# Hymba layer on eight cores: feed-forward weight slots in another order

## The chip, the cores and the metric

The kernel runs on the 8 cores of one Trainium2 chip, all of them with the same program. The metric is the device time of the slowest core in microseconds (us): the median of 3 runs before the change is 674.27 us (674.21 to 674.37).

## What is computed

One decoder layer on 512 tokens of width 2048: RMS norm, one projection, gated linear attention beside sliding-window attention, an output projection, and then the feed-forward, which is all that the change touches. All tensors are float32.

```
gte  = x @ w_gate                       # 2048 -> 5632
conv = conv_b + sum(conv_w[tap] * shifted(gte, 2 - tap))   # causal, width 3, per channel
h    = silu(conv) * (x @ w_up)
y    = RMSNorm(residual + h @ w_down)   # 5632 -> 2048
```

## The kernel before

**Who does what.** Each core owns 64 of the 512 tokens and computes them in full, so each core reads all weights, some 200 MB. For the convolution a core also computes the gate rows of the two tokens ahead of its own, 66 rows in all (`Q`).

**Slots.** The weights come as a list of 188 slots (`NSLOT`) of 128 x 2048 float32, 1 MB each, numbered w. A slot holds four tiles c of 128 x 512. The last 132 slots, from 56 (`W_FFN`), are the feed-forward: its 5632 columns are cut into 11 blocks b of 512 (`FB`), and each block has 4 gate slots, 4 up slots and 4 down slots. The list `FFN` (L59) gives their order: gate 0, up 0, then for each block gate b, down b-1, up b, and at the end gate 10 (slots 172 to 175), up 10 (176 to 179), down 9 (180 to 183), down 10 (184 to 187). A period is thus 12 slots: four gates, four downs, four ups.

**Two kinds of slot.** Gate slots are *direct* (`DIRECT`, L88): TensorE reads the float32 tile as it was loaded (L1393), four matmuls a slot. Up and down slots are *split*: ScalarE copies the slot to `whi` in fp32r (`split_hi`, L685), VectorE writes the rest to `wlo` (`split_lo`, L958), and TensorE does eight matmuls with the two halves (L1403 up, L1411 down). There are three buffer pairs for split slots. The planner (`PLACE`, `FREE_AFTER`, `SPLIT_AT`, L91 to L123) puts the split of a slot at the place in each engine's program where the slot that used its buffer before is done, at most 8 pieces ahead.

**Loads.** SP issues all loads in the order of the slots (loop at L504) into a ring of 12 places in the feed-forward (`HOLDS`, L134; raw_own0 to 4, sums, decay, scored, late0 and 1, gated, mixed). It waits for each place in turn: for a direct slot until TensorE has used it, for a split slot until its low half is written. A place that is free behind one that is not must wait.

**Small steps.** Each engine's program is one list in order of slots, and no instruction passes the one ahead of it. When gate b has ended, ScalarE copies its rows out (`ffn_rows`, L831), TensorE turns them (`turn_gate`, L1508), VectorE scales them (`gate_columns`, L1176), ScalarE and VectorE do the convolution (`conv_start` L841, `conv_taps` L1186), ScalarE the SiLU (`conv_silu`, L848), GpSimd scales it (`silu_scale`, L638). When up b has ended, its rows go out (L833) and are turned (`turn_up`, L1522), and then `hidden` (L1199), `hidden_hi` (L852) and `hidden_lo` (L1203) make the left operand of down b. TensorE waits for `hidden_lo` at the first slot of down b (L1407). Each such step is tied to a slot, counted from the start of the group that follows.

## Time and profile before

| What | Value |
|---|---|
| Median of 3 runs | 674.27 us |
| The profiled execution's own time | 675.03 us |
| Its span, slowest core (core 2) | 673.2 us |
| Spans of the 8 cores | 666.5 to 673.2 us |
| TensorE matmul busy | 598.1 us, 89% |
| VectorE busy | 389.5 us, 58% |
| ScalarE busy | 344.8 us, 51% |
| GpSimd busy | 103.3 us, 15% |
| Read from HBM | 201.00 MB, mean 299 GB/s |

The span runs from the first to the last instruction of the core; 1.8 us of the execution lie outside it. Ends of matmuls are modelled, so the time from the start of one to the start of the next tells more than the duration of one. A load's issue is an instruction of SP; its data land later.

### The profile page before, as it was taken

The page shows a single profiled execution, that of the slowest core. Times are in us where ns is not written, and L with a number is a line of the kernel's source. Part 1 is how long each engine was busy: PE and PEld are TensorE (multiplying, and loading weights), DVE is VectorE, ACT ScalarE, POOL GpSimd, SP SyncE. Part 2 cuts the span into 40 slices and gives each one's busy share as a digit, 9 for nine tenths or more (in the row PEclk, how much of TensorE's full clock was granted, in tenths as well). Part 3 has the DMA queues.
Part 4 walks back from the last instruction along what each step waited for, and adds up shares of the span by engine and source line. Part 5 has one row for each costly group of instructions (what it writes and reads, how often), then busy time and mean ns, then how long its engine had stood idle before and what let it go on. Part 6 is the DMA issues. An engine that isn't in the chain of part 4 may idle for free.

```text
span 673.2 us, 6554 instructions; the slowest of 8 cores (666.5 to 673.2 us)
## 1 busy us (share of the span) xinstructions
PE 598.1 (89%) x2488; PEld 360.8 (54%) x2488; DVE 389.5 (58%) x449; ACT 344.8 (51%) x399; POOL 103.3 (15%) x78
## 2 busy tenths in 40 slices
PE   3999999999999899999988889797979788797964
PEld 2788733347997564445454545454543535354543
DVE  1896314043788788257556472837374845637485
ACT  2852062153788766347364554535353636455375
POOL 1672116710001003111001010101010100101012
PEclk9999999999999999999999989998999999999998
DMA  8946389979998999899999999999999999999931
GB/s 202 336 153 225 110 295 299 300 265 330 341 316 294 346 305 329 267 320 339 344 348 342 324 348 341 346 347 324 330 350 346 349 335 328 349 341 349 341 116 32
DMA packets 28864, 201.96 MB, mean 300 GB/s; under 512 B 3294, under 2 KB 3550, under 8 KB 4894
## 3 DMA queue, kind: packets, MB, share of 16 engines
q1 hardware_dynamic: 28496, 200.07, 87.9%
q0 software_dynamic: 256, 1.20, 1.1%
q8 instruction: 20, 0.33, 0.2%
q10 hardware_dynamic: 80, 0.26, 0.2%
q14 instruction: 12, 0.10, 0.1%
HBM read 201.00 MB, written 0.52 MB: 299 GB/s over the span
## 4 chain that ended last, share of the span: by engine, by line
PE 57%; DMA 15%; ACT 10%; issue 8%; DVE 8%; POOL 1%; SPq 1%; POOLq 0%; ACTq 0%; DVEq 0%
PE ps L1393 20%; DMA raw_sums<-ws 13%; ACT whi L685 5%; PE ps L1292 5%; PE ps L1293 5%; PE ps L1294 5%; PE ps L1341 4%; PE ps L1353 4%; DVE wlo L958 3%; PE ps L1403 3%; PE ps L1411 2%; PE ps L1347 2%; DMA raw_own<-ws 2%; DVE conv L1186 2%; ACT whi_extra L685 1%
## 5 line engine op out<-in xcount | busy, mean ns | idle before, releaser
L958 DVE TENSOR_TENSOR wlo<-raw_own,whi 128x2048 fp32r<-128x2048 f32 (+2 forms) x64 | 105.2, 1656 | 91.1 <-ACT whi L685 91.0
L685 ACT ACTIVATE whi<-raw_own 128x2048 fp32r<-128x2048 f32 (+2 forms) x64 | 87.3, 1375 | 53.0 <-PE ps L1294 23.4
L638 POOL TENSOR_TENSOR silu<-silu,rstd_bcast 128x256 f32<-128x256 f32 x11 | 24.2, 2199 | 351.8 <-ACT silu L848 317.2
L1403 PE MATMUL ps<-whi,ub 128*128 128x512 f32 x116 | 50.0, 431 | 23.3 <-DVE wlo L958 23.3
L958 DVE TENSOR_TENSOR wlo_extra<-raw_own,whi_extra 128x2048 fp32r<-128x2048 f32 (+1 forms) x17 | 36.7, 2163 | 48.8 <-ACT whi_extra L685 48.8
L1411 PE MATMUL ps<-whi,hiddenT 128*128 128x512 f32 x120 | 52.1, 434 | 6.6 <-DVE wlo L958 4.1
L1411 PE MATMUL ps<-wlo,hiddenT 128*128 128x512 f32 x120 | 47.8, 398 | 0.0
L1393 PE MATMUL ps<-raw_own,query_rows 128*66 128x512 f32 x104 | 46.9, 592 | 0.0
L1403 PE MATMUL ps<-wlo,ub 128*128 128x512 f32 x116 | 46.9, 404 | 0.0
L1292 PE MATMUL ps<-uT_hi,whi 128*128 128x512 f32 (+1 forms) x96 | 35.2, 367 | 11.5 <-DVE wlo L958 11.5
L831 ACT ACTIVATE gate_rows<-ps 66x512 f32<-66x512 f32 x11 | 6.5, 593 | 75.8 <-PE ps L1393 75.8
L1403 PEld LDWEIGHTS ps<-whi,ub 128*128 128x128 f32 x116 | 22.3, 192 | 38.7 <-DVE wlo L958 33.5
L685 ACT ACTIVATE whi_extra<-raw_own 128x2048 fp32r<-128x2048 f32 (+1 forms) x17 | 30.7, 1813 | 17.8 <-DMA raw_own<-ws 11.7
L958 DVE TENSOR_TENSOR wlo<-raw_late,whi 128x2048 fp32r<-128x2048 f32 x15 | 34.3, 2289 | 8.3 <-ACT whi L685 8.3
L1393 PE MATMUL ps<-raw_scored,query_rows 128*66 128x512 f32 x80 | 36.0, 593 | 0.0
L1393 PE MATMUL ps<-raw_gated,query_rows 128*66 128x512 f32 x80 | 36.0, 593 | 0.0
L1393 PE MATMUL ps<-raw_mixed,query_rows 128*66 128x512 f32 x80 | 36.0, 593 | 0.0
L1403 PE MATMUL ps<-whi_extra,ub 128*128 128x512 f32 x60 | 26.0, 433 | 11.0 <-DVE wlo_extra L958 11.0
L1293 PE MATMUL ps<-uT_hi,wlo 128*128 128x512 f32 (+1 forms) x96 | 34.9, 363 | 0.0
L1294 PE MATMUL ps<-uT_lo,whi 128*128 128x512 f32 (+1 forms) x96 | 34.9, 363 | 0.0
L1411 PEld LDWEIGHTS ps<-whi,hiddenT 128*128 128x128 f32 x120 | 23.1, 193 | 17.3 <-DVE wlo L958 10.5
L958 DVE TENSOR_TENSOR wlo<-raw_decay,whi 128x2048 fp32r<-128x2048 f32 (+1 forms) x12 | 26.9, 2238 | 8.7 <-ACT whi L685 8.1
(283 smaller groups left out, 1254.8 us busy)
## 6 DMA issues: line engine op xcount, KB each, us to landing
raw_own<-ws SPq DMA_DIRECT2D x84, 1024.0 KB, 16.3
raw_late<-ws SPq DMA_DIRECT2D x24, 1024.0 KB, 20.0
raw_decay<-ws SPq DMA_DIRECT2D x14, 1024.0 KB, 18.7
raw_sums<-ws SPq DMA_DIRECT2D x13, 1024.0 KB, 18.8
raw_scored<-ws SPq DMA_DIRECT2D x13, 1024.0 KB, 14.8
raw_gated<-ws SPq DMA_DIRECT2D x12, 1024.0 KB, 15.4
raw_mixed<-ws SPq DMA_DIRECT2D x10, 1024.0 KB, 15.1
raw_early<-ws SPq DMA_DIRECT2D x5, 1024.0 KB, 6.8
```

The costliest lines, as they stand in the source:

```text
L638: pool.tensor_tensor(sg[:, :, :], sg[:, :, :], rB2[:, 0:OWN].rearrange("p (o t) -> p o t", o=1) .broadcast_to([P, 4, OWN]), ALU.mult).then ...
L685: act.activation(piece(whi, p), piece(raw, p), ACT.Copy).then_inc(hi_done, 1)
L958: dve.tensor_tensor(piece(wlo, p), piece(raw, p), piece(whi, p).bitcast(F32), ALU.subtract).then_inc(lo_done, 1)
L1186: ins = dve.scalar_tensor_tensor(out=cv[:, f, :], in0=gt[:, f, tap:tap + OWN], scalar=par[:, col:col + 1], in1=cv[:, f, :], op0=ALU.mult, ...
L1292: pe.matmul(dst, a[0], b[0], start=first, stop=False, skip_group_check=True)
L1293: pe.matmul(dst, a[1], b[0], start=False, stop=False, skip_group_check=True)
L1294: return pe.matmul(dst, a[0], b[1], start=False, stop=last, skip_group_check=True)
L1341: ins = pe.matmul(ps[7 - g][0:Q, :], uf[:, kt, :], unsplit(w, c), start=kt == 0, stop=kt == KT - 1, skip_group_check=True)
L1353: ins = pe.matmul(ps[5 - g][0:Q, :], uf[:, kt, :], unsplit(w, c), start=kt == 0, stop=kt == KT - 1, skip_group_check=True)
L1393: ins = pe.matmul(ps[0][0:Q, :], uf[:, kt, :], unsplit(w, c), start=first, stop=last, skip_group_check=True)
L1403: ins = pe.matmul(ps[1][:, :], ub[:, kt, :], part, start=first and n == 0, stop=last and n == 1, skip_group_check=True)
L1411: ins = pe.matmul(ps[4 + j][:, :], hT[:, b % 2, c, :], part, start=b == 0 and c == 0 and n == 0, stop=b == FB - 1 and c == QC - 1 and n == ...
```

## The change

The order of the feed-forward slots is given slot by slot. Block 0 alternates gate and up. Blocks 1 to 9 run gate, up, gate, up, gate, down, up, down, gate, down, up, down, where the downs are those of the block before. The last block runs gate, up, gate, gate, up, gate, up, up, then down 9 four times, and down 10 four times. So in slots 172 to 187 the gates are 172, 174, 175 and 177, the ups 173, 176, 178 and 179, and 180 to 187 are what they were. `DIRECT` still holds the gate slots and no others, so ScalarE and VectorE split the same 88 slots as before.

The small steps are now tied to the slot at which their group ends (`ended`): rows out one slot after it; gate columns two after; the convolution three after; SiLU and its scale four after; hidden and its high half three after the end of up, its low half four after. The turns on TensorE stand at the end of the slot that follows the group's last one. The host lays the weights out in the new order.

```diff
--- before.py
+++ after.py
@@ -56,11 +56,19 @@
 
 
 W_GK, W_SM, W_SQ, W_GQ, W_GG, W_XT, W_GV, W_WO, W_FFN = 0, 4, 8, 16, 20, 28, 32, 40, 56
-FFN = [("gate", 0), ("up", 0)]
-for _b in range(1, FB - 1):
-    FFN += [("gate", _b), ("down", _b - 1), ("up", _b)]
-FFN += [("gate", FB - 1), ("up", FB - 1), ("down", FB - 2), ("down", FB - 1)]
-NSLOT = W_FFN + 4 * len(FFN)
+
+
+FFN = []
+for _b in range(FB):
+    _kinds = ("gate up gate up gate up gate up" if _b == 0 else
+              "gate up gate gate up gate up up down down down down" if _b == FB - 1 else
+              "gate up gate up gate down up down gate down up down").split()
+    for _i, _kind in enumerate(_kinds):
+        FFN.append((_kind, _b - (_kind == "down"), _kinds[:_i].count(_kind)))
+FFN += [("down", FB - 1, _j) for _j in range(4)]
+NSLOT = W_FFN + len(FFN)
+LAST_OF = {(_kind, _b): W_FFN + _i for _i, (_kind, _b, _j) in enumerate(FFN) if _j == 3}
+ENDS = {_w: _what for _what, _w in LAST_OF.items()}
 
 
 
@@ -85,7 +93,7 @@
 
 
 
-DIRECT = {W_FFN + 4 * _g + _j for _g, (_kind, _b) in enumerate(FFN) for _j in range(4) if _kind == "gate"}
+DIRECT = {W_FFN + _i for _i, (_kind, _b, _j) in enumerate(FFN) if _kind == "gate"}
 DIRECT |= {*range(W_SQ, W_XT)}
 B_EARLY, B_KEYS, B_LATE = 2, 3, 4
 PLACE, FREE_AFTER = [], []
@@ -458,12 +466,16 @@
 
     def ffn_at(w):
 
-        g, j = (w - W_FFN) // 4, (w - W_FFN) % 4
-        return FFN[g], j, FFN[g - 1] if g else None
+        return FFN[w - W_FFN]
+
+    def ended(w, kind):
+
+        done, b = ENDS.get(w, (None, None))
+        return b if done == kind else None
 
     def slots_done(kind, b):
 
-        return W_FFN + 4 * (FFN.index((kind, b)) + 1)
+        return LAST_OF[kind, b] + 1
 
     block = ctx.enter_context(nc.Block())
 
@@ -641,10 +653,8 @@
 
         for s in range(4 * W_XT, 4 * NSLOT):
             w, c = s // 4, s % 4
-            if w >= W_FFN + 8 and c == 0 and ffn_at(w)[1] == 0:
-                kind, b = FFN[(w - W_FFN) // 4 - 2]
-                if kind == "gate":
-                    silu_scale(b)
+            if c == 0 and ended(w - 4, "gate") is not None:
+                silu_scale(ended(w - 4, "gate"))
             for g in range(2):
                 if s == S_GATED[g]:
                     gla_rstd(g)
@@ -861,12 +871,9 @@
 
         for s in range(4 * NSLOT):
             w, c = s // 4, s % 4
-            if w >= W_FFN + 4:
-                _, j, (kind, b) = ffn_at(w)
-                if j == 0 and c == 0 and kind != "down":
-                    ffn_rows(kind, b)
-                if j == 2 and c == 0 and kind == "up":
-                    hidden_hi(b)
+            for kind in ("gate", "up"):
+                if c == 0 and ended(w - 1, kind) is not None:
+                    ffn_rows(kind, ended(w - 1, kind))
             for g in range(2):
                 if s == S_MIXS[g] + 1:
                     mix_swa_hi(g)
@@ -922,14 +929,12 @@
                 if s == 4 * (W_FFN - 2 + n):
                     u2_split_hi(n)
                     h_square(n)
-            if w >= W_FFN + 4 and c == 0:
-                _, j, (kind, b) = ffn_at(w)
-                if j == 2 and kind == "gate":
-                    conv_start(b)
-                if j == 0 and w >= W_FFN + 8:
-                    kind, b = FFN[(w - W_FFN) // 4 - 2]
-                    if kind == "gate":
-                        conv_silu(b)
+            if c == 0 and ended(w - 3, "gate") is not None:
+                conv_start(ended(w - 3, "gate"))
+            if c == 0 and ended(w - 4, "gate") is not None:
+                conv_silu(ended(w - 4, "gate"))
+            if c == 0 and ended(w - 3, "up") is not None:
+                hidden_hi(ended(w - 3, "up"))
 
 
         for n in range(4):
@@ -1260,16 +1265,14 @@
                     swa_den(i)
                 if s == S_PV[i]:
                     swa_out(i)
-            if w >= W_FFN + 4 and c == 0:
-                _, j, (kind, b) = ffn_at(w)
-                if kind == "gate" and j == 1:
-                    gate_columns(b)
-                if kind == "gate" and j == 3:
-                    conv_taps(b)
-                if kind == "up" and j == 1:
-                    hidden(b)
-                if kind == "up" and j == 2:
-                    hidden_lo(b)
+            if c == 0 and ended(w - 2, "gate") is not None:
+                gate_columns(ended(w - 2, "gate"))
+            if c == 0 and ended(w - 3, "gate") is not None:
+                conv_taps(ended(w - 3, "gate"))
+            if c == 0 and ended(w - 3, "up") is not None:
+                hidden(ended(w - 3, "up"))
+            if c == 0 and ended(w - 4, "up") is not None:
+                hidden_lo(ended(w - 4, "up"))
 
         for n in range(4):
             col = slice(NW * n, NW * n + NW)
@@ -1382,7 +1385,7 @@
                     ins = three(ps[n][0:Q, :], (mixT[:, kt, 0, :], mixT[:, kt, 1, :]), weight(w, c),
                                 m == 0 and c == 0, m == 3 and c == QC - 1)
                 else:
-                    (kind, b), j, _ = ffn_at(w)
+                    kind, b, j = ffn_at(w)
                     first, last = j == 0 and c == 0, j == 3 and c == QC - 1
                     if kind == "gate":
                         kt = QC * j + c
@@ -1567,15 +1570,14 @@
                     turn_h(n)
             if s == 4 * W_FFN + 13:
                 spread_rstd2()
-            if w >= W_FFN + 4 and c == QC - 1:
-                _, j, (kind, b) = ffn_at(w)
-                if ffn_at(w)[0] == ("down", 0):
+            if w >= W_FFN and c == QC - 1:
+                kind, b, j = ffn_at(w)
+                if kind == "down" and b == 0:
                     add_residual(j)
-                if j == 0:
-                    if kind == "gate":
-                        turn_gate(b)
-                    elif kind == "up":
-                        turn_up(b)
+                if ended(w - 1, "gate") is not None:
+                    turn_gate(ended(w - 1, "gate"))
+                if ended(w - 1, "up") is not None:
+                    turn_up(ended(w - 1, "up"))
 
         for w in range(NSLOT):
             slot(w)
@@ -1606,11 +1608,10 @@
     for m in range(4):
         slots += [by_group[n][m] for n in range(4)]
     downs = [column_slots(w_down, NW * n, NW) for n in range(4)]
-    for kind, b in FFN:
-        if kind == "down":
-            slots += [downs[n][b] for n in range(4)]
-        else:
-            slots += column_slots(w_gate if kind == "gate" else w_up, NW * b, NW)
+    blocks = {"gate": [column_slots(w_gate, NW * b, NW) for b in range(FB)],
+              "up": [column_slots(w_up, NW * b, NW) for b in range(FB)]}
+    for kind, b, j in FFN:
+        slots.append(downs[j][b] if kind == "down" else blocks[kind][b][j])
     ws = _np.stack(slots)
     narrow = _np.concatenate([w_in[:, C_SK:C_SK + KVH * HD], w_in[:, C_SV:C_SV + KVH * HD]], axis=1)
     wa = _np.ascontiguousarray(w_in[:, C_GA:C_GA + RANK].reshape(KT, P, RANK).transpose(1, 0, 2)).reshape(P, KT * RANK)
```

## Rows read from the trace of the kernel before

**Rows 1.** The page, slices of the span: TensorE busy, DMA busy, GB/s moved.

```profile
PE   3999999999999899999988889797979788797964
...
DMA  8946389979998999899999999999999999999931
GB/s 202 336 153 225 110 295 299 300 265 330 341 316 294 346 305 329 267 320 339 344 348 342 324 348 341 346 347 324 330 350 346 349 335 328 349 341 349 341 116 32
```

**Rows 2.** Windows of one block: us, then busy per engine, PEclk, DMA share, GB/s.

```profile
323.90:359.50 35.60, 30.99 (x110) 17.22 (x109) 21.16 (x21) 18.23 (x16) 2.20 (x1) 1.00 1.00 345
542.00:579.00 37.00, 30.63 (x108) 16.97 (x107) 21.34 (x20) 18.01 (x17) 2.20 (x1) 1.00 0.99 336
```

**Rows 3.** Windows of 10 us at the start of the feed-forward, same columns.

```profile
260.00:270.00 10.00, 9.22 (x39) 4.32 (x37) 8.86 (x8) 6.90 (x12) 6.97 (x3) 1.00 0.85 308
270.00:280.00 10.00, 10.00 (x28) 3.63 (x27) 0.94 (x5) 1.35 (x4) 1.62 (x3) 1.00 0.82 265
280.00:290.00 10.00, 9.58 (x41) 6.42 (x40) 5.36 (x5) 7.84 (x10) 0.00 (x0) 1.00 0.97 286
290.00:300.00 10.00, 10.00 (x31) 3.91 (x30) 6.54 (x12) 3.90 (x4) 2.19 (x1) 1.00 1.00 326
```

**Rows 4.** Timeline of SP: start, us, queue, line, transfer issued, count.

```profile
259.01 0.45 SPq L541 DMA_DIRECT2D raw_mixed<-ws  x1
269.20 0.33 SPq L541 DMA_DIRECT2D raw_own<-ws  x1
272.63 0.33 SPq L541 DMA_DIRECT2D raw_sums<-ws  x1
276.06 4.41 SPq L541 DMA_DIRECT2D raw_own<-ws  x3
280.52 1.18 SPq L541 DMA_DIRECT2D raw_late<-ws  x2
```

**Rows 5.** Timeline, 614 to 625 us; in brackets idle before and its releaser.

```profile
614.42 1.92 ACT L685 ACTIVATE whi_extra<-raw_own 128x2048 fp32r<-128x2048 f32 x1 [3.50 <-DMA raw_own<-ws]
...
617.74 1.91 ACT L685 ACTIVATE whi<-raw_sums 128x2048 fp32r<-128x2048 f32 x1 [1.40 <-DMA raw_sums<-ws]
...
619.55 0.58 ACT L833 ACTIVATE up_rows<-ps 128x512 f32<-128x512 f32 x1
...
620.18 1.10 PE L1522 MATMUL ps<-consts,up_rows 128*128 128x64 f32 x8 [0.97 <-ACT up_rows L833]
```

**Rows 6.** Timeline of the last slots, 631 to 669 us, same columns.

```profile
631.63 0.59 ACT L831 ACTIVATE gate_rows<-ps 66x512 f32<-66x512 f32 x1 [6.18 <-PE ps L1393]
...
633.55 1.92 ACT L685 ACTIVATE whi_extra<-raw_own 128x2048 fp32r<-128x2048 f32 x1 [1.33 <-PE ps L1403]
...
635.50 2.29 DVE L958 TENSOR_TENSOR wlo_extra<-raw_own,whi_extra 128x2048 fp32r<-128x2048 f32 x1 [9.59 <-ACT whi_extra L685]
...
654.49 0.42 DVE L1203 TENSOR_TENSOR hiddenT<-hidden,hiddenT 128x256 fp32r<-128x256 f32 x1
...
655.05 0.77 PE L1411 MATMUL ps<-whi,hiddenT 128*128 128x512 f32 x1 [2.44 <-DVE hiddenT L1203]
...
658.36 0.40 PE L1411 MATMUL ps<-whi_extra,hiddenT 128*128 128x512 f32 x1
...
660.21 0.39 PE L1411 MATMUL ps<-whi,hiddenT 128*128 128x512 f32 x1
...
663.61 0.39 PE L1411 MATMUL ps<-wlo,hiddenT 128*128 128x512 f32 x1
...
668.68 0.53 SPq L543 DMA_DIRECT2D y<-h  x1
```

**Rows 7.** Tile raw_own, 628 to 650 us: its one transfer there, issue to landing.

```profile
DMA to landing us min/median/max: 17.8/17.8/17.8
```

**Rows 8.** Window at a low granted clock, columns as in rows 2.

```profile
655.00:658.00 3.00, 2.95 (x7) 2.40 (x8) 3.00 (x3) 1.91 (x3) 0.00 (x0) 0.50 0.02 5
```

**Rows 9.** Chain of waits, 583 to 640 us: start, us, what, count.

```profile
621.29 10.30 PE ps L1393 x24
```

## The prediction

> **What bounds the kernel now.** I read the slices of the page first [rows 1]: from the twentieth slice or so to the last but two the DMA engines are busy all the time at about 340 GB/s, while TensorE falls to seven or eight tenths. Then one block at a time by windows [rows 2]: an early block takes 35.6 us, a late one 37.0, the DMA share is 1.00 and 0.99, and TensorE is busy 31.0 and 30.6 us of it. Twelve loads in 37.0 us are 3.08 us a load. So the middle of the feed-forward goes at the pace of the loads; early blocks went a little faster than that because they ate up what the ring of 12 places had in store. No order of slots changes the bytes. What can change is only what lies outside the saturated stretch: a gap in the loads ahead of it, and the work left after the last load has landed.
>
> The gap: in the windows at the start [rows 3] the DMA share falls to 0.85 and 0.82, and the rate stays under 344 GB/s until 300 us. Against 344 the four windows lack 36, 79, 58 and 18 GB/s, which is 5.6 us of loading.
>
> The end: the last load is issued at 628.88 us as the one transfer of that tile, and lands 17.8 us later [rows 7], at 646.7. The last matmul starts at 663.61 [rows 6], ends some 0.2 us later, and the final norm takes up to the span's end, 673.2: 9.4 us. So 17.1 us of feed-forward work stand behind the last landing. That is much: slots 182 to 187 were not begun.
>
> Why so much: each engine runs its list in order. ScalarE's split of slot 177 starts at 617.74, released by its load, and the rows of up 9 (slots 168 to 171), long complete, are copied out behind it, at 619.55 [rows 5]. TensorE waits for them (0.97 us ahead of the turn at 620.18), with gate slots 173 to 175 behind that turn. So TensorE was held at the end of slot 172 by the landing of slot 177. The order of before puts the splits of two more slots ahead of the small steps, because over a run of four gates the three buffers reach six slots on. Then come three gates, 10.30 us [rows 9], 3.43 each, all of them slower than the 3.08 of a load, so TensorE falls back further, and from 631 us on twelve split slots stand in a row.
>
> **The change part by part.** Durations are those of the profiled execution. Nothing is added or removed: 88 splits, the same matmuls, the same 132 loads, the same small steps. A gate slot costs TensorE 3.43 us [rows 9]; a split slot 1.85 (660.21 less 658.36 [rows 6]); both turns together about 1.5 (the turn of up 1.10 [rows 5]; that of gate I take as half of it, its four transposes being half as many operations). A block is 4 x 3.43 + 8 x 1.85 + 1.5 = 30 us. That leaves 7 us of the 37, so alternating alone gains nothing there, and a stall of up to 7 us per block costs nothing. It costs what it is if the loads stop being the limit.
>
> *First part, slots 56 to 63.* SP frees places in order. Before, after the issue at 259.01 it had to wait for gate 56 (269.20), gate 57 (272.63) and gates 58 and on (276.06 and the two that follow it) [rows 4]: one load per 3.43 us, each with idle DMA engines beside it. After, slot 57 is an up slot whose low half is written long before, so its place is free together with that of 56; the next two come after a gate and an up slot, 3.43 + 1.85 = 5.3 us later, and so on: two loads per 5.3 us, 2.65 each, faster than 3.08. The loads then stay saturated from 269.2 on. By about 280 us both orders have freed as many places, so nothing later is lost. Of the 5.6 us, about 1.0 (the window 260 to 270) lies ahead of this and stays. Of the other 4.6 I take 3.0 us, since the rate of before took until 300 to recover although SP had issued two more at 280.52; the bounds are 0 and 4.6. The wait of TensorE for the spread of the second norm moves from the fourth gate slot to slot 59, about 275 us, and its inputs came at 272.6, so it is covered; were that cover gone, it costs that difference, 2 us, within the bounds.
>
> *Middle.* The steps for hidden b end three slots ahead of the first slot of down b, as before. Down 0 moves nearest (slot 69): its four small steps after slot 63 have gates 64, 66 and 68 over them, 10.3 us, beside 3.7 of two ups. I cost it at nothing, up to 1 us for one block if that cover fails, and the 7 us per block take it back.
>
> *Last part.* I lay it out on the landings of before and take off the 3.0 after. Slot 173 is now the split that stands ahead of the rows of up 9 on ScalarE, not slot 177: four landings of 3.08 earlier, 617.74 - 12.3 = 605.4, split to 607.3, rows 607.9, turn 609.0. TensorE starts slot 172 there. Slots 172 to 177 are four gates and two ups, 17.4 us: gate 10 ends at 626.4, not 631.6, though it ends two slots later in the order. (Slot 176 lands at 614.42, halves written by 618.7, in time.) Its rows go out behind ScalarE's high split of slot 180, which lands at 617.74 + 3 x 3.08 = 627.0; with the high split of 179 ahead of it that one runs 627.8 to 629.7. From here VectorE decides. Before, it worked from 635.50 to 654.49 [rows 6], almost without pause, on six low splits of 2.29 or more, the gate columns, the taps and hidden, and then wrote the low half that TensorE waited for: 19.0 us. Its start had waited for ScalarE's split at 633.55, and that one for TensorE to free a buffer. After, there are six low splits again (180 to 185) and the same steps, because the low half moves behind slot 185's split where it stood behind 184's. The start is at 630.6: the high split of 180 is done at 629.7, and the low half of hidden 9 comes first. So 630.6 + 19.0 = 649.6 where 654.49 stood: 4.9 us earlier. From there to the end I leave everything as it was: 0.56 to the first matmul of down 10 and 8.9 us for its four slots [rows 6]. The first of them ran at a granted clock of 0.50 [rows 8], the level of 1.2 GHz, after 2.44 us of idle TensorE; after, the idle is longer, so it will be low again. Bounds for this part: 1.5 us (one further split in VectorE's chain costs 2.3, and ScalarE may be late) to 8 us (VectorE starts at 627).
>
> **Sum.** 4.9 + 3.0 = 7.9 us. The profiled execution was 675.03, its span 673.2 and 1.8 outside it, and it lies 0.76 over the median of 674.27. 675.03 - 7.9 = 667.1; less 0.76 gives **666.4 us**. Its own range is 662 to 671.
>
> **Rivals.**
> - *The loads alone decide, nothing outside moves.* If the early gap is only moved and the small steps at the end hold the same place behind the landings, the time stays at 674.3, within 0.2% (1.3 us, about what can be told from no change). For it: DMA share 1.00 for 340 us [rows 2]. Against: 17.1 us behind the last landing. By the Trainium skill ("Perfetto Trace Analysis", Roofline) a core's share of HBM is 358 GB/s, and a kernel near that is memory-bound; the trace agrees with 345 GB/s in a block, and by that rule alone the order would be worth nothing. Chance 0.09.
> - *The chain at the end starts later (slower).* Gate 10 now ends with slot 177, not 175. If TensorE is as far behind the loads as before, slot 172 ending at 620.2, five more slots (three gates, two ups, 14.0 us) end at 635.3, 3.7 us after the 631.6 of before; rows, columns, taps, SiLU and hidden all start that much later, and with nothing won in the first part the time is 678. It decides from the point where slot 172 starts later than 614.2 (631.6 less 17.4), 5.2 us after my 609.0. Against: the landing of slot 173, not 177, is what holds it. Chance 0.06.
> - *TensorE's clock falls between gates.* A slot at 1.2 GHz took 3.31 us against 1.85 [rows 6], and its stretch was at 0.50 [rows 8]. A gate would take 6.9. With all gates low, a block is 30 + 13.7 = 44 us, 7 over the loads, and ten blocks give 740. With one fall in the last block it is 1.5 to 3.4 us, in my range. Against: TensorE's busy share per block stays as it is and the long idle stretches become shorter. The Trainium skill ("Perfetto Trace Analysis", Matmul Optimizations) wants matmuls back to back in batches, and the change breaks up batches of four gates; blocks of before show 1.00 with a fifth of their time idle [rows 2]. Chance of the large loss 0.03.
> - *The low half is not what decides at the end.* If VectorE keeps up with the loads, the last split follows its landing: 643.7, then 1.0 + 1.2 + 1.2 us of half splits and 0.9 of matmuls, 648.0 against 663.8; the time is 659. Against: six low splits of 2.29 and the small steps fill VectorE. Chance 0.12.
> - *The change doesn't do what it says.* The planner might place splits so that buffers are used otherwise; the order of buffers stays round robin over three, as I read it off the code. Its time would be that of the first rival. Chance 0.02.
>
> **How the numbers follow.** Forecast 0.68; the rivals 0.09, 0.06, 0.03, 0.12, 0.02. Slower by over 0.2%: 0.06 + 0.03 + 0.01 of the first = 0.10. Within 0.2%: 0.09. Faster: 0.81. The range reaches from just under half way to the fast rival to the upper bound of mine: 660 to 672; it leaves out the fast rival's lower part and the cases at 674 and above.
>
> **What would show it.** In the changed profile: SP issues two loads at once at 269.2 and the DMA share in 270 to 290 is over 0.95; the last landing falls from 646.7 to about 643.7; the turn of up 9 comes near 606 rather than 620.2; the low half of hidden 10 is written at about 646.6 rather than 654.5; 3 of TensorE's gate matmuls still fill 2.6 us. Wrong would be: idle DMA engines between 300 and 640 us, gates at the low clock, or a wait of TensorE at the first slot of down 10 that ends later than 652.

## The result, and the profile after

| | before | after |
|---|---|---|
| median, us | 674.24 | 671.15 |
| executions, lowest and highest | 20, 672.42 to 676.76 | 20, 669.62 to 712.65 |
| ratio of after to before [95%] | | 0.996 [0.9949, 0.9971] |
| profiled execution, us | 675.03 | 670.36 |
| its span, slowest core | 673.2 (core 2) | 668.6 (core 6) |

The change gains 3.1 us where 7.9 were forecast. Executions in which the cores of one die ran some per cent longer at a lower granted clock, such as the one of 712.65 us, are left out of the ratios and of the medians that stand beside the experiments.

The slices of the page of after answer to [rows 1]:

```profile
PE   3999999999999899999999969999899989989854
...
PEclk9999999999999999999999997888788888979877
DMA  8945388989999999899999999999999999999941
GB/s 222 333 158 209 125 291 289 307 278 322 333 320 301 328 310 346 287 331 345 344 345 344 325 338 349 343 343 334 338 345 342 347 339 333 342 344 344 311 166 32
```

TensorE's share no longer sinks to seven tenths in the middle, but its clock row falls to sevens and eights, and the DMA rows are as before: nines, some 340 GB/s. The 38th slice, near 620 us, carries 311 GB/s at a full share, where before had 341. That is the mark of a step that was missed.

To see where the time went I took the landings of the weight tiles from the traces of all eight cores. Two of them cut the feed-forward well: slot 75 (the gap is over) and slot 187 (the last load). Means of eight cores, us:

| stretch | before | after | difference |
|---|---|---|---|
| start to landing of slot 67 | 268.9 | 268.2 | -0.7 |
| landing 67 to 75 (early gap) | 29.4 | 28.5 | -0.9 |
| landing 75 to 172 (middle) | 300.4 | 301.2 | +0.8 |
| landing 172 to 187 (last loads) | 45.7 | 47.5 | +1.8 |
| of it, landing 181 to 182 | 3.1 | 6.2 | +3.1 |
| landing 187 to the span's end (tail) | 25.1 | 21.1 | -4.0 |

The sum is -3.0 us. The first row lies ahead of every slot that the change moves; two programs differ there by as much as two cores do, and I count it to neither side.

**Early gap.** Windows of after, 10 us each, for [rows 3]:

```profile
260.00:270.00 10.00, 9.18 (x39) 4.79 (x38) 8.10 (x9) 6.78 (x12) 7.30 (x4) 1.00 0.76 275
270.00:280.00 10.00, 9.79 (x31) 4.62 (x30) 5.22 (x6) 3.62 (x2) 0.70 (x2) 1.00 0.94 333
280.00:290.00 10.00, 10.00 (x36) 4.83 (x35) 3.61 (x3) 4.90 (x4) 0.00 (x0) 1.00 1.01 324
290.00:300.00 10.00, 10.00 (x37) 5.47 (x37) 6.50 (x14) 6.80 (x9) 1.05 (x1) 1.00 1.00 332
```

and SP's timeline of after, for [rows 4]:

```profile
257.68 0.47 SPq L553 DMA_DIRECT2D raw_mixed<-ws  x1
267.89 0.33 SPq L553 DMA_DIRECT2D raw_own<-ws  x1
268.26 0.43 SPq L553 DMA_DIRECT2D raw_sums<-ws  x1
273.16 6.30 SPq L553 DMA_DIRECT2D raw_own<-ws  x3
```

SP issues in pairs, 5.3 us apart, as forecast. But it still issues nothing from 257.7 to 267.9, and the dip now lies in 260 to 270 (0.76, 275 GB/s). After it the share is full and the rate is still 324 and 332, not 344.

The rows of before are those of core 2, the ones of after those of core 6. The same core in before is the fairer comparison:

```profile
260.00:270.00 10.00, 9.60 (x32) 3.86 (x33) 6.68 (x9) 5.00 (x11) 6.09 (x4) 1.00 0.86 307
270.00:280.00 10.00, 10.00 (x37) 5.29 (x36) 0.23 (x1) 2.25 (x2) 0.00 (x0) 1.00 0.76 248
```

With 329 and 340 GB/s in the next two windows, core 6 of before lacks 4.4 us of loading against 344 GB/s, not the 5.6 of core 2. After lacks 3.3 us. The difference is 1.1 us, close to the 0.9 of the landings.

**Middle.** Windows of one block and of a piece of it, for [rows 2]:

```profile
323.90:359.50 35.60, 35.60 (x128) 20.51 (x126) 23.84 (x24) 19.36 (x19) 4.66 (x2) 1.00 1.00 344
440.00:450.00 10.00, 10.00 (x32) 6.11 (x31) 6.56 (x3) 6.34 (x4) 0.00 (x0) 0.81 1.00 342
542.00:579.00 37.00, 34.75 (x112) 20.42 (x112) 20.91 (x20) 17.84 (x16) 2.46 (x1) 0.85 1.00 336
```

TensorE is busy 34.75 us of the late block where it was busy 30.63, at a granted clock of 0.85. The loads move at the same 336 GB/s.

**Last part.** Timeline of ScalarE, TensorE, VectorE and POOL (GpSimd) in after, in one order of time, for [rows 5] and [rows 6]:

```profile
601.88 1.92 ACT L695 ACTIVATE whi_extra<-raw_scored 128x2048 fp32r<-128x2048 f32 x1 [1.71 <-DMA raw_scored<-ws]
603.70 0.57 ACT L843 ACTIVATE up_rows<-ps 128x512 f32<-128x512 f32 x1
605.17 1.00 PE L1525 MATMUL ps<-consts,up_rows 128*128 128x64 f32 x8
619.99 3.59 PE L1396 MATMUL ps<-raw_sums,query_rows 128*66 128x512 f32 x8
622.57 0.61 POOL L674 DMA_DIRECT2D fgain<-final_norm  x1 [0.30 <-POOL silu L650]
626.74 0.57 ACT L841 ACTIVATE gate_rows<-ps 66x512 f32<-66x512 f32 x1
634.02 1.92 ACT L695 ACTIVATE whi_extra<-raw_late 128x2048 fp32r<-128x2048 f32 x1 [2.09 <-DMA raw_late<-ws]
635.97 2.29 DVE L963 TENSOR_TENSOR wlo_extra<-raw_late,whi_extra 128x2048 fp32r<-128x2048 f32 x1 [3.46 <-ACT whi_extra L695]
639.87 2.29 DVE L963 TENSOR_TENSOR wlo<-raw_decay,whi 128x2048 fp32r<-128x2048 f32 x1
640.49 4.52 POOL L650 TENSOR_TENSOR silu<-silu,rstd_bcast 128x256 f32<-128x256 f32 x1 [17.31 <-ACT silu L858]
642.07 2.35 DVE L963 TENSOR_TENSOR wlo<-raw_own,whi 128x1024 fp32r<-128x1024 f32 x2
645.10 0.42 DVE L1204 TENSOR_TENSOR hidden<-silu,ps 128x256 f32<-128x256 f32 x1 [0.67 <-issue]
649.23 0.42 DVE L1208 TENSOR_TENSOR hiddenT<-hidden,hiddenT 128x256 fp32r<-128x256 f32 x1
649.79 0.77 PE L1414 MATMUL ps<-whi,hiddenT 128*128 128x512 f32 x1 [5.44 <-DVE hiddenT L1208]
659.31 0.39 PE L1414 MATMUL ps<-wlo,hiddenT 128*128 128x512 f32 x1
```

The rows of up 9 are copied out at 603.70 where before had 619.55, behind the split of slot 173 as laid out; gate 10 ends at 623.6 (its last slot runs from 619.99) where 631.6 stood, and its rows are copied out at 626.74; the low half of hidden 10 is written at 649.23 where 654.49 stood. Core 2 of before is late in everything, though: slot 172 landed there at 602.3, at 598.7 on the mean of its eight cores, and on core 6 of after at 599.0 (mean 597.9). On the mean of eight cores the low half of hidden 10 comes 3.9 us earlier, at 647.1 and not 651.0. And one line here belongs to no step of the prediction: POOL's load of the final norm's gain at 622.57. It is one transfer of 512 KB. Its tile's row in after, and then the DMA queues of core 6 from 618 to 636 us:

```profile
DMA to landing us min/median/max: 11.7/11.7/11.7
```
```profile
q1 hardware_dynamic: 710, 5.17, 87.7%
q0 software_dynamic: 80, 0.52, 12.1%
```

In before the same line is issued by POOL at 648.59, two microseconds after all weights have landed on that core, and lands in 5.0:

```profile
646.09 2.20 POOL L638 TENSOR_TENSOR silu<-silu,rstd_bcast 128x256 f32<-128x256 f32 x1 [34.63 <-PE ps L1411]
648.59 0.61 POOL L664 DMA_DIRECT2D fgain<-final_norm  x1 [0.29 <-POOL silu L638]
```

POOL's list has the gain load at slot 180. The scaling of SiLU of block 10 stood at slot 180 too, ahead of the load and so holding it until 648. In the new order gate 10 ends with slot 177, the scaling moves to slot 181, and the load is no longer behind it. It now runs against the last six weight loads: q0 takes 12.1% of the engines' time, slot 182 lands 6.2 us behind slot 181 on the mean (5.6 to 7.0 on the eight cores), and ScalarE's split of slot 182 waits for it until 634.02. The last transfer, issued at 615.85, lands 31.1 us later, at 646.9:

```profile
DMA to landing us min/median/max: 31.1/31.1/31.1
```

### The profile page after: what moved, and what is told of

It is laid out like the page before. It is cut to its first block, busy times and chain, and to the rows that moved or that the text cites. A ratio compares the mean times of both kernels' runs of the same rounds, so it can differ in the third digit from the quotient of the medians.

```text
span 668.6 us, 6553 instructions; the slowest of 8 cores (664.9 to 668.6 us)
## 1 busy us (share of the span) xinstructions
PE 615.9 (92%) x2488; PEld 380.6 (57%) x2488; DVE 387.0 (58%) x449; ACT 343.6 (51%) x399; POOL 106.6 (16%) x78
## 4 chain that ended last, share of the span: by engine, by line
PE 56%; DMA 23%; DVE 7%; ACT 7%; issue 4%; POOL 2%; SPq 0%; POOLq 0%; ACTq 0%; DVEq 0%
DMA raw_sums<-ws 13%; PE ps L1396 12%; PE ps L1406 7%; PE ps L1414 6%; PE ps L1295 5%; PE ps L1297 5%; PE ps L1296 5%; DMA raw_late<-ws 5%; PE ps L1344 4%; PE ps L1356 4%; DVE wlo L963 4%; DMA raw_scored<-ws 4%; ACT whi L695 3%; PE ps L1350 2%; DMA raw_own<-ws 2%
## 5 line engine op out<-in xcount | busy, mean ns | idle before, releaser
L1396 PE MATMUL ps<-raw_own,query_rows 128*66 128x512 f32 x248 | 121.8, 637 | 0.0
L963 DVE TENSOR_TENSOR wlo<-raw_own,whi 128x1024 fp32r<-128x1024 f32 (+2 forms) x52 | 77.7, 1510 | 38.4 <-ACT whi L695 38.1
L695 ACT ACTIVATE whi<-raw_own 128x1024 fp32r<-128x1024 f32 (+2 forms) x52 | 63.9, 1247 | 37.8 <-PE ps L1297 21.2
L1396 PEld LDWEIGHTS ps<-raw_own,query_rows 128*66 128x66 f32 x248 | 35.4, 147 | 63.1 <-issue 60.2
L1406 PE MATMUL ps<-whi,ub 128*128 128x512 f32 x116 | 56.4, 486 | 0.0
L963 DVE TENSOR_TENSOR wlo<-raw_late,whi 128x2048 fp32r<-128x2048 f32 x15 | 34.3, 2290 | 19.9 <-ACT whi L695 19.9
L695 ACT ACTIVATE whi<-raw_late 128x2048 fp32r<-128x2048 f32 x15 | 28.6, 1913 | 27.4 <-PE ps L1414 21.5
L1414 PE MATMUL ps<-whi_extra,hiddenT 128*128 128x512 f32 x56 | 27.4, 490 | 8.9 <-DVE hiddenT L1208 6.4
L1414 PEld LDWEIGHTS ps<-wlo,hiddenT 128*128 128x128 f32 x120 | 25.2, 210 | 6.9 <-issue 2.2
L1406 PEld LDWEIGHTS ps<-wlo,ub 128*128 128x128 f32 x116 | 24.0, 207 | 8.7 <-issue 4.4
L963 DVE TENSOR_TENSOR wlo<-raw_scored,whi 128x2048 fp32r<-128x2048 f32 (+1 forms) x8 | 16.2, 2023 | 21.6 <-ACT whi L695 21.6
## 6 DMA issues: line engine op xcount, KB each, us to landing
raw_late<-ws SPq DMA_DIRECT2D x24, 1024.0 KB, 27.1
raw_decay<-ws SPq DMA_DIRECT2D x14, 1024.0 KB, 28.5
```

The costliest lines, as they stand in the source:

```text
L695: act.activation(piece(whi, p), piece(raw, p), ACT.Copy).then_inc(hi_done, 1)
L963: dve.tensor_tensor(piece(wlo, p), piece(raw, p), piece(whi, p).bitcast(F32), ALU.subtract).then_inc(lo_done, 1)
L1396: ins = pe.matmul(ps[0][0:Q, :], uf[:, kt, :], unsplit(w, c), start=first, stop=last, skip_group_check=True)
L1406: ins = pe.matmul(ps[1][:, :], ub[:, kt, :], part, start=first and n == 0, stop=last and n == 1, skip_group_check=True)
L1414: ins = pe.matmul(ps[4 + j][:, :], hT[:, b % 2, c, :], part, start=b == 0 and c == 0 and n == 0, stop=b == FB - 1 and c == QC - 1 and n == ...
```

## The experiments

The chips differ: the kernel before took 674.3 to 682.1 us beside these runs, so each is told by its ratio to the kernel before on its own chip, with the 95% interval, and by its stretches as in the table above. The stretches are those of one profiled execution; where several programs on one chip had the same middle, it differed by up to 1.4 us. Where the edit is shown against the changed kernel, "late gain" is the edit of the first one.

**Late gain.** POOL's load goes back behind the scaling:

```diff
-            if s == 4 * (NSLOT - 8):
+            if s == 4 * (NSLOT - 7):
```

> The changed kernel with one edit: GpSimd issues the 512 KB load of the final norm's gain at slot 181, behind the SiLU scale of block 10, not at slot 180, ahead of it. Theory A (this load, now issued at 622.57 us in the middle of the weight stream, holds up the last weight loads): the wait of 5.6 to 7.0 us between the landings of slots 181 and 182 goes back to about 3.1, the last landing comes 1.5 to 3 us earlier, and the time is 0.3 to 0.5% below that of the changed kernel, a ratio to before of 0.991 to 0.993. Rival B (the last landings are late because nine rather than five loads are in flight, or because TensorE's clock is at 0.81): the ratio stays at 0.996.

Measured: 0.9903 [0.9865, 0.9941]. Landing 181 to 182 takes 2.9 us, as in before (3.1), though the last loads as a whole took 47.0 in this profile. The changed kernel was not run on this chip, so the ratio can't be held against 0.996.

> The changed kernel itself, beside the others on one chip. Both theories: ratio to before near 0.996, the landing of slot 182 5.6 to 7.0 us after that of 181.

The changed kernel on another chip of this kind gave 0.9931 [0.9904, 0.9958], not the 0.996 that I expected, with 6.1 us from landing 181 to 182, at no clock of 0.81. Then the changed kernel and the late gain on one chip:

> The changed kernel, to be held against e11 on one chip in the same rounds. Theory A: slower than e11 by 2 to 3.5 us. Rival (the late landing of slot 182 is made up by the tail behind it): within 1 us of e11.

> e1 again (gain's load at slot 181), beside the changed kernel on one chip. Theory A: ratio to before 0.003 to 0.005 under that of the changed kernel. Rival: the two ratios within 0.0015.

Measured: 0.9929 [0.9904, 0.9955], median 670.2, for the changed kernel, 0.9913 [0.9877, 0.995], median 668.7, for the late gain. Landing 181 to 182 is 6.2 and 3.0 us, the last loads 48.2 and 46.0, the mean span 665.8 and 664.4, the tail 20.3 and 20.8. The queue's row of the late gain from 618 to 636 us has no q0 any more:

```profile
q1 hardware_dynamic: 860, 6.26, 99.7%
```

So the load costs the last landings 2.2 us here. On the chip of the 0.9931 the changed kernel's last loads took 47.8 us, and two programs with the late gain 46.2 and 46.4 (below): 1.4 to 1.6 us. A part comes back as a shorter tail: from the landing of slot 172 to the end the load costs 1.7 us. The time differs by 1.5 us in the medians and 1.1 by the ratios, with intervals that overlap. That the early load delays the last landings is shown; its price in the time of the changed kernel is not told apart from nothing, and by these numbers it is 1 to 2 us, less than the 2 to 3.5 that I had expected.

The change itself gained more on these two chips (0.9931 and 0.9929) than on the first (0.996), though no more than 4.8 us. What makes the chips differ is open.

**Early gain in the old kernel**, the converse:

```diff
-            if s == 4 * (NSLOT - 8):
+            if s == 4 * (NSLOT - 16):
```

> The kernel before with one edit: the load of the final norm's gain is issued at slot 172 (behind the SiLU scale of block 9, near 611 us), not at slot 180 behind that of block 10 (648.59 us). Theory A: it falls into the weight stream, one landing is some 3 us late, and the kernel before gets 1.5 to 3 us slower, ratio 1.002 to 1.005. Rival B: no change, 1.000.

Measured: 1.0034 [1.0008, 1.006], last loads 47.7 us (46.2 in the old order of the next run, on the same chip), the tail 27.6. Here the same load ahead of the last weights makes a kernel slower, by 0.34%. Landing 181 to 182 is not the late one (3.3 us): the load is issued at 618.8 on the slowest core and lands 11.0 us later, ahead of both.

**The changed kernel's code with the old order of slots:**

```diff
-FFN = []
-for _b in range(FB):
...
-FFN += [("down", FB - 1, _j) for _j in range(4)]
+FFN = [(_kind, _b, _j) for _kind, _b in
+       [("gate", 0), ("up", 0)] + [_g for _b in range(1, FB - 1) for _g in (("gate", _b), ("down", _b - 1), ("up", _b))] +
+       [("gate", FB - 1), ("up", FB - 1), ("down", FB - 2), ("down", FB - 1)] for _j in range(4)]
```

> The changed kernel's code with the order of slots of the kernel before (four gates, four downs, four ups): only the slots to which the small steps are tied differ from before. Theory A: the order is what moves the end, so this is within 0.2% of before (0.998 to 1.002); hidden moves one slot later, the SiLU one earlier. Rival: the places of the small steps make the gain, and the ratio is 0.996 or less.

Measured: 1.0019 [0.9991, 1.0048]. The other places of the small steps are worth nothing by themselves; the gain is the order's.

**Only the last block in the new order** (old order up to slot 171, late gain). Its edit is the list above, with the last block's sixteen slots as in the change.

> The order of before up to slot 171, the changed order in slots 172 to 187 alone, and the gain's load at slot 181. Theory A (the gain of the change is made by the start of the last block and lost to the gain's load; the alternation of blocks 0 to 9 brings 1 us at the start): ratio 0.992 to 0.995, TensorE's mean clock stays near 0.98. Rival (TensorE has to be close behind the loads when it enters the last block, which needs the alternation all along): 0.997 to 1.000. In the old order slot 171 is an up slot, so the rows of up 9 again stand behind a split further ahead, which speaks for the rival.

Measured: 0.9961 [0.9936, 0.9985], tail 24.7 us where the late gain has 19.9. The turn of up 9 ends 17.2 us after the landing of slot 172, where it is 6.8 us with the late gain and 19.6 in the old order throughout (means of eight cores, same chip). So TensorE has to be close behind the loads when the last block begins, and the alternation before it makes that so, though the blocks in the middle take no less time for it.

**Only the first two blocks in the new order**, then the old one:

> The changed code with the changed order in blocks 0 and 1 alone (slots 56 to 75); from block 2 on four gates, four downs, four ups, as before. Theory A: the landings of slots 67 and 75 are 28.4 us apart (29.4 before), the rest of the time is as before: ratio 0.997 to 1.000. Rival (the early alternation is the whole gain): 0.996 or less.

Measured: 0.9995 [0.9968, 1.0021]. Landing 67 to 75 takes 28.2 us (29.1 in the kernel before on this chip), the tail 26.0. The first part's own gain is within what these rounds can tell from nothing.

**An up slot first in block 0** (late gain too), so that the first places come free earlier:

```diff
-    _kinds = ("gate up gate up gate up gate up" if _b == 0 else
+    _kinds = ("up gate up gate up gate gate up" if _b == 0 else
```

> e1 with one edit: block 0 runs up, gate, up, gate, up, gate, gate, up, so slot 56, at which SP stood from 257.7 to 267.9 us, is an up slot whose place is free once its low half is written, near 261. Theory A (what is left of the early gap is this stand, ten us without an issue): the issue of the load after it comes near 261, the DMA share of 260 to 270 is over 0.9 rather than 0.76, the landing of slot 75 comes 1.5 to 3 us earlier, and the time falls by as much. Rival (the rate stays low there for another reason, since the share was 1.0 at 324 and 332 GB/s from 280 to 300 us): less than 1 us.

Measured: 0.9892 [0.9859, 0.9925]; landing 67 to 75 is 27.1 us, 28.2 in the changed kernel on the same chip and 27.9 with the late gain and the low half first (below). Windows of this run:

```profile
260.00:270.00 10.00, 8.83 (x38) 4.66 (x37) 9.09 (x9) 8.50 (x13) 7.30 (x4) 1.00 1.00 336
270.00:280.00 10.00, 10.00 (x33) 5.16 (x32) 4.56 (x6) 4.06 (x4) 2.79 (x2) 1.00 0.80 272
```

One load goes out at 261.77 and fills the window 260 to 270; the dip then comes ten microseconds later, so slot 75 lands 0.8 to 1.1 us earlier and not the 1.5 to 3 that I expected. The gain in time of this edit alone was not measured: no run with the late gain alone stood beside it. Both edits together gave 0.9892 where the changed kernel gave 0.9931 on this chip, with intervals that overlap.

**Fewer matmuls.** Late gain, and in blocks 1 to 9 the up slots leave out the product with the low half, so the output is not the reference's:

```diff
-                        for n, part in enumerate(weight(w, c)):
+                        halves = weight(w, c)[0:2 if b in (0, FB - 1) else 1]
+                        for n, part in enumerate(halves):
```

> e1 without the matmuls of the low half of the up weights in blocks 1 to 9 (they are left out; the splits stay): 3.7 us less TensorE work in a block of 37. Theory A (the middle goes by the loads, whatever TensorE's clock): the landings of slots 75 and 172 stay as far apart as in e1 (304.4 us), within 1.5. Rival B (TensorE at 0.81 or with spells at 0.50 is what holds the middle): they come closer by 3 us or more.

Measured in one execution: 673.98 beside 681.0, a quotient of 0.990, and landing 75 to 172 in 304.7 us against 305.4 of the changed kernel on the same chip. The late block:

```profile
542.00:579.00 37.00, 27.77 (x85) 15.39 (x83) 20.10 (x20) 16.46 (x14) 2.46 (x1) 0.82 1.00 337
```

The same window of the changed kernel on this chip:

```profile
542.00:579.00 37.00, 31.35 (x108) 18.94 (x107) 20.98 (x20) 17.59 (x16) 2.46 (x1) 0.91 1.00 334
```

TensorE is busy 3.6 us less in a block, at a lower clock (0.82 and 0.91), and the landings are no closer: the middle goes by the loads.

**The low half of hidden 10 first.** Late gain, and in the last block VectorE writes the low half right behind hidden, ahead of the split of slot 185:

```diff
-            if c == 0 and ended(w - 4, "up") is not None:
+            if c == 0 and ended(w - 4, "up") not in (None, FB - 1):
                 hidden_lo(ended(w - 4, "up"))
+            if c == 0 and ended(w - 3, "up") == FB - 1:
+                hidden_lo(FB - 1)
```

> e1 (gain's load at slot 181) with one edit: VectorE writes the low half of hidden 10 at slot 182, right behind hidden, and not at slot 183 behind the low split of slot 185. Theory A (the end is set by VectorE's list, in which that 2.3 us split and ScalarE's high split ahead of it stand before the low half TensorE waits for): TensorE's wait at the first slot of down 10 falls from 5.4 to about 2.2 us, and the time is 2 to 3.2 us (0.3 to 0.5%) below e1. Rival (TensorE only waits later, for the split of slot 185 or 187 which has moved behind): within 1 us of e1.

Measured: 0.9848 [0.9814, 0.9881], tail 17.1 us against 21.1 of the changed kernel and 21.4 of the up slot first on the same chip. Timeline of VectorE and TensorE in this run:

```profile
651.70 0.42 DVE L1204 TENSOR_TENSOR hidden<-silu,ps 128x256 f32<-128x256 f32 x1 [0.68 <-issue]
652.60 0.42 DVE L1208 TENSOR_TENSOR hiddenT<-hidden,hiddenT 128x256 fp32r<-128x256 f32 x1 [0.48 <-ACT hiddenT L862]
...
653.17 0.77 PE L1416 MATMUL ps<-whi,hiddenT 128*128 128x512 f32 x1 [1.44 <-DVE hiddenT L1208]
```

0.9 us lie between hidden and its low half where after has 4.13 (645.10 to 649.23), and TensorE waits 1.44 us instead of 5.44. Against the up slot first on the same chip, which has the late gain too, the medians differ by 3.2 us (671.4 and 674.6). So VectorE's list does set the end, and one step stood in it in the wrong place.

**The three edits together** (late gain, up slot first, low half first):

> The three edits together: gain's load at slot 181 (e1), low half of hidden 10 at slot 182 (e5), block 0 begun with an up slot (e8). Theory A: the parts are the early gap, the last landings and VectorE's list at the end, and they add: ratio 0.981 to 0.985. Rival (they overlap): no better than e5, 0.985 to 0.987.

Measured: 0.9823 [0.979, 0.9857], median 671.0 where the kernel before took 681.8; landing 67 to 75 is 27.1 us, the tail 17.5. It is faster than the kernel before, and its interval lies below those of the changed kernel on three other sets of runs. It isn't told apart from the low half first (0.9848).

> The kernel before, for a profile on the chip of the experiments. Both theories: slot 182 lands 3.1 us after slot 181, 25 us from the last landing to the end of the span.

The kernel before, once more as its own control: 679.35 in one execution, landing 181 to 182 in 3.0 us, last loads 45.9 and tail 25.7 us, close to the table.

**The gain load in mid stream**, issued by POOL at slot 100, then by SP in the weights' own queue ahead of the load of slot 112:

```diff
-            if s == 4 * (NSLOT - 8):
+            if s == 4 * (NSLOT - 88):
```

> e1 with the gain's load issued at slot 100, in the saturated middle, instead of slot 181. Theory A in its first form (512 KB more in the stream cost what they weigh at 344 GB/s): 1.5 us over e1, ratio 0.992 to 0.993. Theory A2 (the load's rows go to few DMA engines or come in between on them, and it costs the 3 us of one late landing; in the middle the ring takes that up, since only the sum of bytes per engine counts at the end): within 1 us of e1. If it costs 3 us or more also here, the load itself is dear wherever it stands.

```diff
+            if (kind, n) == ("w", NSLOT - 76):
+                slots_used(sp, W_FFN)
+                sp.dma_start(fgain[:, :], final_norm.partition_broadcast(OWN)).then_inc(fgain_loaded, 16)
             to = raw[RING[d]]
...
-            if s == 4 * (NSLOT - 8):
...
-                pool.dma_start(fgain[:, :], final_norm.partition_broadcast(OWN)).then_inc(fgain_loaded, 16)
```

> e1 with the gain's load issued by SP on the queue of the weights, ahead of the load of slot 112, near 370 to 380 us, and not by GpSimd. e10 had it from GpSimd in the middle, and its landings of slots 75 and 172 lay 308.2 us apart, not 304.4. Theory A3 (the price of 3 us and more is that of the second queue, which cuts in between the weight rows of all engines): here 305 to 306 us apart, that is the 1.5 us that 512 KB weigh at 344 GB/s. Rival (it is the shape of the load, 64 rows that go to few engines): 308 us here too.

Measured: 0.9931 [0.9895, 0.9968] on POOL's queue and 0.9964 [0.9937, 0.9991] on SP's, where the late gain in the same rounds had 0.9913. Landing 75 to 172 takes 308.2 us with the load on POOL's queue against 305.3 in the three edits together (same rounds), and 303.8 on SP's against 300.6 of the late gain (same rounds): 2.9 and 3.2 us, each from one profile. By its bytes the load would take 524288 / 344 GB/s = 1.5 us. In the middle it costs twice its bytes, on either queue; among the last loads it cost 1.4 to 2.2 us. So my theory that the second queue is what costs falls, and so does the one that the ring absorbs a load in the middle. Why the load is dear there stays open.

## Why the prediction was right or wrong

**What bounds the kernel: right.** The middle goes by the loads. TensorE's busy time per block rose by 4 us with the clock, and fell by 3.6 with the matmuls left out, and landing 75 to 172 stayed: 301.2 us against 300.4 of before, and 304.7 against 305.4. The rival that the loads alone decide was wrong for the reason given: there was work behind the last landing. By the Trainium skill ("Perfetto Trace Analysis", Roofline) 358 GB/s is a core's share of HBM; the block windows show 336 to 345, before and after, and the order moved none of them.

**First part, "Of the other 4.6 I take 3.0 us": mis-sized, 0.9 measured.** The pairs of loads came as laid out. Three things were wrong in the term. The 5.6 us that were to be had were read on core 2; core 6 lacked 4.4. SP's silence of 10.2 us before the first pair stayed, and freeing places faster helps only from the first freed place on; the run with an up slot first, which puts one load into that silence, has 0.8 to 1.1 us less. And I took 344 GB/s as what a full share moves; behind the dip it moved 324 and 332 for twenty microseconds. What keeps the rate low there at a share of 1.00 is open. The run with the first two blocks alone showed no gain in time at all.

**Middle: nothing, as forecast** (+0.8 us in the mean landings, and no more than two programs differ).

**Last part: the mechanism right, 4.9 forecast, 2.2 measured** from the landing of slot 172 to the end (70.8 and 68.6 us, means of eight cores). The rows of up 9 no longer hang behind the split of slot 177, and VectorE's chain decides. With the 3.0 taken off, the forecast has gate 10 ending at 623.4 and its rows copied out at 626.7; core 6 shows 623.6 and 626.74. That these times hit so well is in part luck: core 2 of before, from which they were worked out, lay 3.6 us behind the mean in the landing of slot 172 and core 6 of after only 1.1, and that makes up for most of the 3.0 that the first part did not bring. The low half of hidden 10 was forecast at 646.6 and came at 649.23. VectorE's chain started at 627.6, as forecast, but it sat idle 3.46 us for slot 182, which landed 3 us late, and 0.67 us ahead of hidden for POOL's scaling, which took 4.52 us where I had the 2.20 of before.

**The steps that failed, beside the 3.0:**

- *"I lay it out on the landings of before and take off the 3.0 after."* The landings did not stay. The prediction moved the small steps by their slots and did not ask what other transfers stood in POOL's list behind them. The gain load stood behind the scaling at slot 180; moving the scaling by one slot set the load free 26 us earlier, into the loads that decide the end. The last loads took 1.8 us more: the last landing was forecast at 643.7 and came at 646.9 on the slowest core. Taking the load away gave 2.2 us of the landings back, 1.7 us of the stretch from slot 172 to the end, and 1.1 to 1.5 us of the time, which is within the noise.
- *"From there to the end I leave everything as it was."* The last part of the way grew by 0.9 us: the four slots of down 10 take 9.4 us from their first matmul to their last, and took 7.9 in before; what follows is 0.7 shorter. TensorE is at the low clock for 4.5 us of these four slots, and was for 1.1 (means of eight cores). I had said that the clock would be low again, not that it would stay low longer.

The sum: of the 4.9 us between the forecast -7.9 and the measured -3.0, 2.1 are the first part, 1.8 the last loads, 0.9 the tail and 0.8 the middle, less the 0.7 of the start. On the two other chips the change gained up to 4.8 us, and there too landing 67 to 75 took 28.2 us and slot 182 landed 6.1 and 6.2 us behind slot 181.

**The low clock rival: the clock fell, and in the middle it cost nothing.** In after it fell to a level that I had not in mind, 0.81, gates and all. In the two further profiles of the changed kernel it fell to 0.50, for 37.5 and 33.7 us of the 297 between 300 and 597 us, where before had 10.7 (means of eight cores). It was down and up slots that ran then, almost never gates (10 of 2075 gate matmuls in the first of the two profiles), so the rival had named the wrong slots. The loads hid it: on one chip landing 75 to 172 took 304.4 us with 39.2 us at 0.50 (late gain) and 304.6 with 17.5 (the old order). The forecast of 740 us assumed 0.50 for all gates.

**What would have ended later than 652 did not:** TensorE's wait at the first slot of down 10 ends at 649.79. It is 5.44 us long where it was 2.44, and the first slot of down 10 runs at a low clock as before:

```profile
650.00:655.00 5.00, 5.00 (x13) 3.94 (x14) 2.18 (x3) 1.36 (x2) 0.00 (x0) 0.51 0.02 5
```

## What to carry to other kernels

When a change moves a small step by even one slot, list everything that stands behind it in the same engine's queue, transfers above all: a load that nobody moved can come free and run against the loads that decide the end. Read a term that you mean to add up on more than one core: here two cores of one profile differed by 1.2 us in the same gap (5.6 and 4.4). Where the middle of a kernel goes by its loads, cost only the gap ahead of them and the work behind the last landing, and there look first at which engine's list stands in a wrong order: one small step moved ahead of one split was worth about as much here (0.9892 to 0.9848 on one chip) as the whole change of order on the first chip (0.996; 0.993 on the two others). A gap in the loads is closed by freeing the first place earlier, not by freeing the later ones faster.

## What the runs showed of the hardware that was not expected

- **A third granted clock.** On core 6 of after the rows show 0.81 in the window 440 to 450 above, and it stays there for 172 us on the mean of the cores, while before had short stretches at 0.50 only. The level is neither 1.2 nor 2.4 GHz. It was there on all eight cores, and absent from two further profiles of the same kernel on two other chips, so the order of slots alone does not bring it. The Trainium skill ("TensorE: Matmul & The Clock Gate", Seeing it yourself) names a limiter of the peak current that takes a whole die to 13/16 of the clock, which is 0.81; the trace agrees in the value, and not in the whole die: with the gain load in mid stream, cores 0 and 1 were at 0.81 for 159 and 156 us, and cores 2 and 3 of the same die not at all. Those two cores took 671.4 and 674.4 us, the other six 671.2 to 675.8, so here too the level cost nothing that can be seen.
- **A 512 KB load to 64 partitions costs about 3 us in the middle of a saturated stream (2.9 and 3.2)** where its bytes are 1.5, on either queue, and lands in 4.5 to 5.4 us when it runs alone, in 10.3 to 11.7 on POOL's queue beside the stream and in 29.0 on SP's.
- **POOL's scaling ended 0.6 us behind VectorE's split, however long that took.** It is one operation of 128x256. In the middle of after a split had 1.88 us to go when it started, and it took 2.46; in block 10 of after a split and the two halves of the next followed without a break for 3.94 us (the rows at 639.87 and 642.07 above), and it took 4.52; in before the split had 1.61 us to go, and it took 2.20. What is left over is 0.58 or 0.59 us each time. The split behind the scaling is in turn the longer one, 2.66 us in ten of the eleven blocks of before, where the others are 2.29:

```profile
645.41 2.29 DVE L958 TENSOR_TENSOR wlo_extra<-raw_late,whi_extra 128x2048 fp32r<-128x2048 f32 x1
647.78 2.66 DVE L958 TENSOR_TENSOR wlo<-raw_decay,whi 128x2048 fp32r<-128x2048 f32 x1
```

  The Trainium skill ("GPSIMD Engine Reference", Specifications) says that GpSimd shares its SBUF interfaces with VectorE and contends with VectorE's instructions that have two inputs there. VectorE's splits have two, and the trace agrees, with 0.58 us of the scaling left when they end. Spans on POOL are rough, and no run took the splits away.
